# Convolution, unit norms and three modulation groups moved into the first projection stage

**Profiler page.** The page is one execution under the profiler, slowest core; times in us unless marked ns, Lnnn a source line. Parts: engine busy times, 40 slices in busy tenths (PEclk is TensorE's granted clock), DMA queues, the critical chain, the costliest instruction groups (busy, mean ns, idle before and its releaser), DMA issues. The chain is left out here.

```text
span 4560.7 us, 52207 instructions
## 1 busy us (share of the span) xinstructions
PE 3676.5 (81%) x18322; PEld 2914.3 (64%) x18322; DVE 2624.2 (58%) x3030; ACT 1944.7 (43%) x2407; POOL 798.8 (18%) x674
## 2 busy tenths in 40 slices
PE   5999796457868199999599999878589766999982
PEld 3888463157856178887477777365377555877762
DVE  3210676446644689997633342678433346988875
ACT  2110353334432177776322222473254215777762
POOL 0000301023322013222300000223233011211113
PEclk7999897678989599999699999588599887999996
DMA  5221704654333299998622221335521618999995
GB/s 205 83 85 48 251 10 153 245 144 127 102 141 115 78 353 397 397 396 303 200 79 88 79 69 54 95 125 187 195 69 49 155 70 297 392 392 392 392 345 205
DMA packets 457994, 862.37 MB, mean 189 GB/s; under 512 B 91648, under 2 KB 201408, under 8 KB 451664
## 3 DMA queue, kind: packets, MB, share of 16 engines
q1 hardware_dynamic: 418880, 750.01, 46.4%
q0 software_dynamic: 26704, 92.08, 5.7%
q10 hardware_dynamic: 12224, 17.83, 1.1%
HBM read 710.54 MB, written 144.56 MB: 187 GB/s over the span
## 5 line engine op out<-in xcount | busy, mean ns | idle before, releaser
L1453 DVE TENSOR_TENSOR exp_w_rest<-exp_raw,exp_w_top 128x2048 fp32r<-128x2048 f32 x402 | 911.9, 2290 | 189.3 <-ACT exp_w_top L1359 186.5
L1359 ACT CAST exp_w_top<-exp_raw 128x2048 fp32r<-128x2048 f32 x402 | 767.6, 1916 | 294.0 <-DMA exp_raw<-in_moe_w 107.1
L1260 PE MATMUL exp_up<-exp_w_top,exp_xt_top 128*128 128x512 f32 x1072 | 426.7, 398 | 8.4 <-DVE exp_xt_rest L1458 5.5
L1262 PE MATMUL exp_up<-exp_w_top,exp_xt_rest 128*128 128x512 f32 x1072 | 424.0, 396 | 0.0
L1261 PE MATMUL exp_up<-exp_w_rest,exp_xt_top 128*128 128x512 f32 x1072 | 423.6, 395 | 0.0
L3364 PE MATMUL proj_acc<-proj_h_top,proj_w_top 128*128 128x512 f32 (+1 forms) x848 | 333.4, 393 | 14.0 <-DVE proj_h_rest L3257 8.2
L3365 PE MATMUL proj_acc<-proj_h_rest,proj_w_top 128*128 128x512 f32 (+1 forms) x848 | 322.4, 380 | 0.0
L3366 PE MATMUL proj_acc<-proj_h_top,proj_w_rest 128*128 128x512 f32 (+1 forms) x848 | 322.3, 380 | 0.0
L1260 PEld LDWEIGHTS exp_up<-exp_w_top,exp_xt_top 128*128 128x128 f32 x1072 | 204.9, 191 | 53.8 <-issue 10.6
L1261 PEld LDWEIGHTS exp_up<-exp_w_rest,exp_xt_top 128*128 128x128 f32 x1072 | 205.1, 191 | 44.1
L1262 PEld LDWEIGHTS exp_up<-exp_w_top,exp_xt_rest 128*128 128x128 f32 x1072 | 204.7, 191 | 44.5
(11 more groups left out here) (573 smaller groups left out, 8464.8 us busy)
## 6 DMA issues: line engine op xcount, KB each, us to landing
exp_raw<-in_moe_w SPq DMA_DIRECT2D x210, 1024.0 KB, 13.4
exp_raw<-in_w_gate SPq DMA_DIRECT2D x64, 1024.0 KB, 9.4
exp_raw<-in_w_up SPq DMA_DIRECT2D x64, 1024.0 KB, 8.3
exp_raw<-in_w_down SPq DMA_DIRECT2D x64, 1024.0 KB, 8.8
proj_raw<-in_w_in SPq DMA_DIRECT2D x39, 1024.0 KB, 5.3
conv_w<-in_w_mod SPq DMA_DIRECT2D x24, 1024.0 KB, 10.7
scratch_rows<-exp_y POOLq DMA_DIRECT2D x35, 512.0 KB, 6.5
gdn_x<-scratch_g_t SPq DMA_DIRECT2D x20, 768.0 KB, 7.5
```

Source lines behind the costliest of these rows:

```text
L1260: pe.matmul(out, l_top, w_top[s][:, cs], start=(kk == 0), stop=False)
L1262: last = pe.matmul(out, l_rest, w_top[s][:, cs], start=False, stop=(kk == n_k - 1))
L1359: act.copy(w_top[slot(at, u, Q)][:, :], raw[slot(at, u, R)][:, :]).then_inc(top_done, 1)
L1453: dve.tensor_tensor(w_rest[s][:, :], raw[slot(at, u, R)][:, :], w_top[s][:, :].bitcast(F32), ALU.subtract).then_inc(rest_done, 1)
```

**Starting point.**

| | us |
|---|---|
| time, median of 3 runs | 4556.4 (4552.8 to 4557.3) |
| the profiled execution, its own time | 4562.45 |
| its span | 4560.7 |
| PE busy in the span | 3676.5 (81%) |
| DVE busy | 2624.2 (58%) |
| ACT busy | 1944.7 (43%) |
| POOL busy | 798.8 (18%) |

**Computes.**

```python
def modulate(x, g, shift, scale):
    return rms_norm(x, g) * (1.0 + scale) + shift

def short_conv(x, w):                      # CONV_K = 3
    L = x.shape[1]
    p = CONV_K // 2
    xp = jnp.pad(x, ((0, 0), (p, p), (0, 0)))
    return jax.nn.silu(sum(xp[:, i:i + L] * w[i] for i in range(CONV_K)))

def l2_normalize(t):
    return t * lax.rsqrt(jnp.sum(t * t, axis=-1, keepdims=True) + EPS)

# in hybrid_layer; x is (1, 1024, 1024), xc is (1, 256, 1024)
sh1, sc1, gt1, sh2, sc2, gt2 = jnp.split((jax.nn.silu(c) @ w_mod + b_mod)[:, None, :], 6, axis=-1)
p = modulate(x, norm1_g, sh1, sc1) @ w_in            # 3600 columns
pc = modulate(xc, norm1_g, sh1c, sc1c) @ w_in
q, k, v, qkv, gate, ab = jnp.split(p, IN_SPLIT_POINTS, axis=-1)
# attention on q, k, v; the delta rule on gdn_inputs(qkv, ...) and gdn_inputs(qkvc, ...):
#   q, k, v = split(short_conv(qkv, conv_w), 3 parts of 512)
#   q = l2_normalize(q per head of 128) * 128 ** -0.5;  k = l2_normalize(k per head of 128)
```

**Modification.**

`norm_project` becomes `project_conv`, and `short_conv_l2_modulation` goes. The twelve blocks of the delta rule's columns are projected before the attention's, each into three (or two) neighbouring banks of a half of the six-bank ring. ScalarE multiplies the banks by the middle tap into SBUF, VectorE adds the other two taps straight from PSUM, ScalarE applies SiLU, GpSimd squares, TensorE sums the squares two blocks later into the two banks that held the transposes, ScalarE takes the logarithm and the exponential, VectorE scales; only the finished block is stored. The three modulation groups are summed on VectorE, one 128x2048 row block at a time, which is loaded into the same two raw buffers as the weights; TensorE adds over the partitions once for a group. The delta rule no longer loads the context part of the query blocks, which is no longer written.

```diff
 # build
-        norm_project(nc, "proj", k, ..., [(w_in[:, 0:1024], s["qk_t"]), (w_in[:, 1536:3072], s["g_raw_t"])], project1_order)
+        project_conv(nc, "proj", k, ..., (w_in[:, 0:1024], s["qk_t"]),
+                     (w_in[:, 1536:3072], s["g_t"]), a["conv_w"][0], [a["c"][0], a["c_2"][0]],
+                     [(0, a["w_mod"][0], a["b_mod"][0], s["mod1"], 2048), (0, a["w_mod"][0], a["b_mod"][0], s["mod1"], 4096),
+                      (1, a["w_mod_2"][0], a["b_mod_2"][0], s["mod2"], 0)])
         diff_attention(...)
-        short_conv_l2_modulation(nc, "conv", k, s["g_raw_t"], a["conv_w"][0], s["g_t"], ...)
 # delta_rule, load_x
-                        t = tile(m, d)
-                        sp.dma_start(W[d]["x"][m % 3][:, :, :], g_v[:, :, t * P:(t + 1) * P]).then_inc(x_in[d][m % 3], 16)
+                        t, first = tile(m, d), 0 if lat(m) else H2
+                        sp.dma_start(W[d]["x"][m % 3][:, first:NCB, :], g_v[:, first:NCB, t * P:(t + 1) * P]).then_inc(x_in[d][m % 3], 16)
 # project_conv
-    Q, XB, OB, UC = 4, 3, 6, 2 * P
+    Q, XB, OB, UC, R, AB, YB = 4, 3, 4, 2 * P, 2, 6, 3
...
+    def pieces(b):
+        lo = CTX if b < H2 else 0
+        return [(a, min(BANK, T - a)) for a in range(lo, T, BANK)]
...
+        if s[0] == "conv":
+            ring = 0
+            slot[s] = AB // 2 * (s[1] % 2)
+            mine = range(slot[s], slot[s] + AB // 2)
...
+    fills = [("w", u) for u in range(2 * Q)]
+    for s in steps:
+        if s[0] == "prep" and s[1] >= 2 * Q:
+            fills.append(("w", s[1]))
+        elif s[0] == "mod":
+            fills.append(("m", s[1]))
...
+        mod_sum = area[:, 0:4 * BANK]
+        y = [area[:, 4 * BANK + i * T:4 * BANK + (i + 1) * T] for i in range(YB)]
 # sync: small loads at the start; a raw buffer is filled again when its last reader is done
+                fill(1)
+                for i, cond in enumerate(conds):
+                    sp.dma_start(c_in[:, i, :], columns(cond), ...).then_inc(consts_in, 16)
+                for i in range(3):
+                    sp.dma_start(tap[:, i, :], columns(taps[i]), ...).then_inc(consts_in, 16)
...
+                def load_bias(g_no):
+                    _, _, mod_b, _, lo = mods[g_no]
+                    sp.wait_ge(mod_cleared, g_no + 1)
+                    sp.dma_start(mod_sum[0:1, :], ...).then_inc(bias_in, 16)
 # scalar
+                def conv_block(s):
...
+                    if normed:
+                        for i in range(min(late, len(pieces(c)))):
+                            log(c, i)
+                    act.wait_ge(acc_ready, place[s] + 1)
...
+                    act.activation(y[b % YB][:, low(b):T], acc_flat[:, at:at + T - low(b)], ACT.Copy, scale=tap[:, 1, b:b + 1]).then_inc(middle_done, 1)
+                    if normed:
+                        for i in range(late, len(pieces(c))):
+                            log(c, i)
+                        root(c)
+                    act.wait_ge(conv_done, b + 1)
+                    act.activation(y[b % YB][:, low(b):T], y[b % YB][:, low(b):T], ACT.Silu).then_inc(silu_done, 1)
 # gpsimd
+                        pool.wait_ge(silu_done, b + 1)
+                        part = y[b % YB][:, low(b):T]
+                        pool.tensor_tensor(sq[b % 2][:, low(b):T], part, part, ALU.mult).then_inc(squared, 1)
+                    elif s[0] == "modout" and s[1] + 1 < len(mods):
+                        pool.wait_ge(acc_ready, place[s] + 1)
+                        pool.memset(mod_sum, 0.0).then_inc(mod_cleared, 1)
 # vector
+                def modulate(q):
+                    loaded(dve, ("m", q))
...
+                    dve.scalar_tensor_tensor(mod_sum, raw_of(("m", q)), c_act[:, cond, q % KD:q % KD + 1], mod_sum,
+                                             ALU.mult, ALU.add).then_inc(mod_used, 1)
+                def conv_block(s):
...
+                    dve.wait_ge(middle_done, b + 1)
+                    for a, e in spans:
+                        dve.scalar_tensor_tensor(out[:, a + 1:e], acc_flat[:, at + a - lo:at + e - 1 - lo], tap[:, 0, b:b + 1], out[:, a + 1:e],
+                                                 ALU.mult, ALU.add)
+                    dve.drain()
+                    for a, e in spans:
+                        last = dve.scalar_tensor_tensor(out[:, a:e - 1], acc_flat[:, at + a + 1 - lo:at + e - lo], tap[:, 2, b:b + 1], out[:, a:e - 1],
+                                                        ALU.mult, ALU.add)
+                    last.then_inc(conv_done, 1)
+                    c = b - 2
+                    if 0 <= c < NORM:
+                        part = y[c % YB][:, low(c):T]
+                        dve.wait_ge(root_done, c + 1)
+                        dve.scalar_tensor_tensor(part, part, float(P) ** -0.5 if c < H2 else 1.0, sq[c % 2][:, low(c):T],
+                                                 ALU.mult, ALU.mult).then_inc(unit_done, 1)
 # tensor
+                    for q in before.get(s, []):
+                        free(q)
+                    if s[0] == "conv":
+                        b, c = s[1], s[1] - 2
+                        pe.wait_ge(h_done, n)
+                        for i, (a, m) in enumerate(pieces(b)):
+                            last = features(n_tok + b // 2, b % 2, acc[:, slot[s] + i, 0:m], a, a + m)
+                            if i == len(pieces(b)) - 1:
+                                last.then_inc(acc_ready, 1)
+                            if 0 <= c < NORM and i < len(pieces(c)):
+                                square_sum(c, i)
...
+                    elif s[0] == "modout":
+                        pe.wait_ge(mod_used, KD * (s[1] + 1))
...
+                        for q in range(4):
+                            last = pe.matmul(bank[32 * q:32 * q + 32, :], k.ones[:, 0:32], mod_sum[:, q * BANK:(q + 1) * BANK], start=True, stop=True)
 # order of the steps, the same for every engine
+    for u in range(n_tok, n_conv):
+        for c in range(2):
+            steps.append(("conv", 2 * (u - n_tok) + c))
...
+        if s[0] == "conv" and s[1] in (4, 8):
+            out.append(("modout", s[1] // 4 - 1))
+        if s[0] == "feat" and s[1:4] == (n_conv, 1, CTX):
+            out.append(("modout", n_mods - 1))
+        out += [("prep", u) for u in range(Q, n_units) if last[u - Q] == i]
+        if s[0] == "conv":
+            out += [("mod", 2 * s[1]), ("mod", 2 * s[1] + 1)]
```

More of the change, by code:

```diff
@@ L2027, with project_conv @@
 N_BLOCKS2 = N_EXP2 + EXTRA
-def norm_project(nc, name, k, parts, g, tok, small, feat, order):
+def project_conv(nc, name, k, parts, g, tok, small, feat, conv, taps, conds, mods):
     tiles = [(i, src[a:a + P, :]) for i, (src, _, _) in enumerate(parts) for a in range(0, src.shape[0], P)]
@@ L2047, in norm_project @@
     n_tok = len(units)
[L2048 to L2052, removed]
+    conv_w, conv_out = conv
+    units += [conv_w[:, a:a + UC].rearrange("(k p) c -> p k c", p=P) for a in range(0, conv_w.shape[1], UC)]
+    n_conv = len(units)
+    feat_w, feat_out = feat
+    units += [feat_w[:, a:a + UC].rearrange("(k p) c -> p k c", p=P) for a in range(0, feat_w.shape[1], UC)]
     N_U = len(units)
@@ L2055, in norm_project @@
     ns = small_w.shape[1]
[L2056 to L2064, removed]
-    with Phase(nc, name) as ph:
-        gain = ph.sb("gain", [P, len(parts), D])
-        sh = ph.sb("sh", [P, len(parts), D])
-        x = ph.sb("x", [P, XB, D])
+    N_M = len(mods) * KD
@@ new lines, in project_conv, with width @@
+    steps = project_conv_order(n, n_tok, n_conv, N_U, len(mods))
+    groups = [s for s in steps if s[0] in ("tok", "small", "conv", "feat", "modout")]
+    place = {s: j for j, s in enumerate(groups)}
+    def pieces(b):
+        lo = CTX if b < H2 else 0
+        return [(a, min(BANK, T - a)) for a in range(lo, T, BANK)]
+    def width(s):
+        if s[0] in ("tok", "modout"):
+            return BANK
+        return ns if s[0] == "small" else s[4] - s[3]
+    plain_no, slot, before, stores = {}, {}, {}, {}
@@ new lines, in project_conv @@
+    holder, ring, at_slot = {}, 0, [0] * OB
+    for s in groups:
+        if s[0] != "conv":
+            p = plain_no[s] = len(plain_no)
+            stores[s] = at_slot[p % OB]
+            at_slot[p % OB] += 4 if s[0] == "modout" else 1
+        if s[0] == "modout":
+            continue
+        if s[0] == "conv":
+            ring = 0
+            slot[s] = AB // 2 * (s[1] % 2)
+            mine = range(slot[s], slot[s] + AB // 2)
+        else:
+            slot[s] = ring % AB
+            ring += 1
+            mine = [slot[s]]
+        before[s] = sorted({holder[i] for i in mine if i in holder}, key=lambda q: place[q])
+        for i in mine:
+            holder[i] = s
@@ new lines, in project_conv @@
+    aux = []
+    for s in groups:
+        if s[0] == "conv" and 0 <= s[1] - 2 < NORM:
+            aux += [("sum", s[1] - 2, i) for i in range(len(pieces(s[1] - 2)))]
+        elif s[0] == "modout":
```

(216 more changed lines are left out.)

292 lines of the change are left out of this document (81 added, 211 removed).

**Forecast.** The first projection was taken as TensorE-bound, the separate convolution stage as bound by nothing for long. 4556.4 - 147.6 (stage) + 17.6 (square sums) + 4 (column sums) + 12 (stalls, small loads) = 4442 us, range 4425 to 4470.

**Effect.** New time over old: 0.9727, so faster.

| | before | after |
|---|---|---|
| time, median of 4 runs, us | 4556.9 (4552.8 to 4562.8) | 4435.0 (4430.8 to 4443.7) |
| the profiled execution, its own time / its span | 4562.45 / 4560.7 | 4430.82 / 4429.1 |
| ratio of the times, 95% interval | | 0.9727 (0.9713 to 0.9741) |
| attention's first load starts at | 470.59 | 500.87 |
| delta rule's first instruction starts at | 893.04 | 777.02 |

The account below looks back on a forecast made before the run.

Parts of the forecast that it names:

- bound by nothing for long: Separate convolution stage: no engine limits it for long, with 60 us of PE and 79 of DVE in 151 us, clock 0.61.
- The removed stage: Separate convolution stage before the delta rule: deleting it takes 147.6 us off the end, since stages follow one another.
- The square sums: First projection, TensorE: sums return at full cost, 2.42 us per 1280-wide block, about 17.6 us for eight blocks.
- The modulation groups: First projection, TensorE: modulation matmuls go to VectorE, leaving three small bias-and-column sums, an estimated 4 us.
- Stalls and small loads: First projection: an allowance of 12 us for stalls and five extra small loads at the start.
- VectorE's added work: First projection: multiply-adds and norm scalings add about 105 us beside 15 already there, fitting into some 175 us.
- A whole further block of slack: First projection: a block's PSUM banks have a whole further block of slack; no separate size given.
- The fear that GpSimd would slow the tap additions: First projection: POOL disturbs DVE, the old multiply-add having averaged 2221 ns; among the reasons for the 12 us allowance.
- The strongest way to the other side: First projection: the elementwise chain stands before the next block, an estimated 11 us for each of 12 blocks, about 4562 us.
- a warmer start of the delta rule: Stage after the removed one: a possible gain from a warmer start, left out of the sum without a size.

**Why the prediction was right, and where its terms were off.**

The main cause of the gain is that the separate convolution stage is gone. It took 147.6 us, and all of it stood on the path: with that stage run a second time the kernel before took 149.1 us more. Its work now runs inside the first projection, which TensorE binds: ScalarE and VectorE do 98 and 129 us in 200 us there, behind TensorE's 193.

The forecast called the old stage "bound by nothing for long". That is true of its engines but not of its loads: for 60 of its 147.6 us the DMA queues were full, as this stretch of the kernel before shows (the last three numbers are the granted clock, the busy share of the DMA engines and GB/s).

```profile
772.00:832.00 60.00, 31.84 (x125) 5.47 (x124) 49.08 (x28) 12.62 (x20) 19.55 (x7) 0.56 1.02 415
```

The change spreads the modulation loads over the projection's blocks, where all loads together move 206 GB/s at a share of 0.59. The forecast had no sum for the loads; that they fit was not worked out beforehand.

- The likeliest time was 4442 us and the measured one 4435.0. The removed stage, forecast at 147.6 us, was sized right.
- The forecast let 33.6 us come back in the projection, and 30.3 did. The parts differ from the forecast's, and that the sum came so close is partly luck: one term was 7 us too small, another about as much too large, and some 6 us of the measured gain lie in later stages for which the forecast had no term.
  - The square sums were put at 17.6 us (the forecast's own price of 2.42 us for 1280 columns gives 17.4 for its eight blocks). A 1280-column block takes 15.99 us with its sums and 13.78 without, and 18.13 with every sum done twice: the sums cost their own length on TensorE, 2.14 to 2.21 us a block, which makes 15.4 to 15.9 for the eight. With the late start of the blocks (3.9) and the modulation groups (10.8) taken off the 30.3 us, 15.6 are left. With every sum done twice the projection's blocks took 11.5 us more, as waits that were there before were partly filled.
  - The modulation groups were put at 4 us on TensorE. This term was mis-sized: with the groups moved to a stage of their own, the projection was 10.8 us shorter. 3.7 us of that are the column sums, 5.6 us TensorE's waits for VectorE ahead of them. Behind the last of these waits the granted clock was 0.76 from 412 to 416 us; without the groups it was 1.00 all the way from 405 to 430 us, so a part of the rest is clock.
  - Stalls and small loads were put at 12 us together. The convolved blocks started 3.9 us later than before. With the five small loads behind the weight loads the projection ended 4.3 us earlier, and by the scatter of the other traces about 3 us of that is the loads' doing. Hardly any stall is left for ordinary blocks; those at the column sums are the 5.6 us above.
  - VectorE's added work was put at 105 us and measured 110, which did fit.
- "A whole further block of slack" for a block's PSUM banks held as far as it was tested. With two more VectorE passes, 3 us, in the middle of every block's chain, a block still took 16.1 us. The modulation sums have no such slack, and that the forecast did not see: with the same passes TensorE waited 20.4 us at the three column sums instead of 5.6, its clock fell to half for some microseconds behind a wait, and the projection ended 19.4 us later. In the changed kernel each of the three waits ends when the last row block of a group, whose load into the shared raw buffers comes late, has been added (VectorE stood idle for it for 2.5, 2.5 and 3.9 us).
- The fear that GpSimd would slow the tap additions did not come true, since they no longer meet: in none of the five traces with the new projection does a tap addition run beside a square of GpSimd, and in the changed kernel none of 1023 columns took over 1284 ns. In the old stage the addition, with both operands in SBUF, took 1.55 us alone and up to 3.60 beside a square. What meets the squares now is the modulation sum, with both large operands in SBUF: it takes 2339 ns at the least and up to 4222 beside a square. The Trainium skill (page "SBUF — State Buffer", section "Who interferes with whom") states that a VectorE instruction with two SBUF inputs contends with a GpSimd instruction that reads SBUF. The trace agrees. That an addition with one operand in PSUM would have been spared beside a square is not shown by any run here.
- The strongest way to the other side, the chain standing before the next block for 11 us each, did not happen: the last block takes 13.78 us of TensorE with the chain beside it, and the last block of 1280 columns had taken 13.77 before.
- The forecast left out a warmer start of the delta rule. These two traces show none: from its first instruction to the next expert stage's first gather they have 685.7 us before and 685.5 after. So the context loads that the delta rule no longer makes brought nothing that shows.

The gain splits like this: with convolution and norms alone inside the projection and the modulation groups in a stage of 75 us, the kernel took 4505.1 us, 57 us less than before; the rest of the 122 us came with the groups. At the delta rule's start the two shares are 49.1 and 66.9 us.

Of the 121.9 us, 116.0 by the traces are reached at the delta rule's first instruction. The remaining 6 come in later stages that the change does not touch, and only a part of them is placed (below).

**What to carry to other kernels.**

A stage in which every engine is half idle can be worth its whole stretch if its work can run beside a stage that one engine binds: add up what lands on the binding engine, check that the sums of the other engines and of the loads fit, and only then ask about waits. Elementwise work that trails the binding engine by a block or two cost next to nothing here; a result that the binding engine must take up before it can go on is a join, and its last input (a load into a shared buffer, a backlog) sets a wait that grows with any further work. Small strided loads (about 3 us here) belong behind the large ones that the start waits for.

**What the runs showed of the hardware that was not expected.**

TensorE's clock in a stage far from the change came out differently. In the second layer, the 64 matmuls of scores just before the selection begins ran at the granted clock 0.50 to their end in the kernel before, at the lower level, 1.2 GHz:

```profile
2923.06 37.78 PE L3613 MATMUL pick_IS<-pick_ki,pick_qi 64*128 64x512 f32 x64 [0.61 <-ACT pick_rel L3705]
```

The same by stretch (columns of the earlier trace rows):

```profile
2927.00:2945.00 18.00, 18.00 (x33) 8.01 (x32) 11.80 (x9) 9.08 (x11) 4.72 (x2) 0.50 0.18 58
2945.00:2963.00 18.00, 18.00 (x31) 7.81 (x30) 10.78 (x8) 8.38 (x9) 2.34 (x1) 0.50 0.09 29
```

After the change the same 64 took 33.0 us instead of 37.8. The last 11 us of them, with 3 us of the matmuls behind them, ran at 0.97, so nearly all at 2.4 GHz:

```profile
2801.61 27.44 PE L3872 MATMUL pick_IS<-pick_ki,pick_qi 64*128 64x512 f32 x52 [0.61 <-ACT pick_rel L3964]
2829.52 5.08 PE L3872 MATMUL pick_IS<-pick_ki,pick_qi 64*128 64x512 f32 x12 [0.48 <-ACT pick_rel L3964]
```

```profile
2810.00:2823.00 13.00, 13.00 (x25) 6.02 (x24) 8.78 (x8) 5.77 (x8) 2.37 (x1) 0.50 0.25 81
2823.00:2837.00 14.00, 13.52 (x37) 6.05 (x36) 11.01 (x8) 8.91 (x9) 2.35 (x1) 0.97 0.11 39
```

In the 50 us ahead of these matmuls TensorE was busy for 41.1 us in both. Both traces with the old projection (the second with the stage run twice) have 0.50 there to the end, and all five with the new one have the higher clock; from the delta rule's start to the end of the span the former take 3667.7 and 3668.0 us, the latter 3649.7 to 3663.0. Of the gain in the two profiled executions 4.8 us are in this place. Why the clock rises earlier there stays open: no run isolates it, and seven traces are few.

A change of ScalarE's table between logarithm, exponential and SiLU cost 1.28 us, three times for each of the eight blocks with norms; the next activation started 0.01 to 0.02 us behind the load. The 24 loads of the new projection average 1283 ns. The Trainium skill (page "ScalarE: Activation LUTs", section "What ACT_TABLE_LOAD costs") states 1283 ns for the load and a further drain of about 1380 ns at each switch. The trace agrees on the load; the drain is not in it, and the measurement decides.
